# A decoder layer on eight cores: the opening, both query groups and the second recurrence put into another order of tiles

## The chip, the cores and the metric

The kernel runs on the eight cores of one Trainium2 chip. A core has engines with queues of their own: TensorE (PE in the profile; its weight loads are PEld), VectorE (DVE), ScalarE (ACT), GpSimd (POOL) and SyncE (SP), which here only issues transfers. They wait for each other by semaphores. The metric is the device time of the slowest core, in microseconds (us). The median of three runs is given, and one execution was profiled.

## The reference

One step of a decoder layer, on 512 prompt tokens and on 8 sequences of 8 new tokens:

```
mod = silu(c) @ w_ada + b_ada                      # six vectors of 2048: sh1 sc1 gt1 sh2 sc2 gt2
hn  = rmsnorm(x, g_norm1) * (1 + sc1) + sh1
q, k, v, xl, gl = split(hn @ w_in)                 # 1024 columns each
attn = stick_breaking(rmsnorm(q), rmsnorm(k), v)   # samples: also 1024 cached keys in pages
xc  = causal_conv4(xl)
r, i = sigmoid(xc @ w_a + b_a), sigmoid(xc @ w_x + b_x)      # block by block, 8 blocks of 128
log_a = -8 * r * softplus(-lam);  h = scan(exp(log_a), sqrt(1 - exp(2 log_a)) * i * xc)
x   = x + gt1 * (concat(attn, h * gelu(gl)) @ w_out)
hn2 = rmsnorm(x, g_norm2) * (1 + sc2) + sh2
ug, uv = split(causal_conv3(hn2 @ w_up))           # 6144 each
y   = x + gt2 * ((gelu(ug) * uv) @ w_down)
```

## The kernel before

**Work of a core.** Every core runs the same program on the prompt rolled to its place. It has 64 prompt tokens of its own, 2 ahead of them for the convolutions, and the 8 tokens of one sample sequence: 74 rows. Only xl, k and v are computed for all 512 prompt tokens on every core (the recurrence and the keys need them). All weights, 330.5 MB with the small loads, stream through every core.

**Tiles.** The weights come as 296 tiles ("units") of 1.05 MB, 128 x 4 x 512 float32, into a ring of buffers `raw`: five (`FIXED`), a sixth until the second xl group has ended, and nine from `START2` on, after the last part of the second gate group (gl 1, part 3). SyncE asks for them in order, each as soon as its buffer's last reader is done. At unit `C_ALL_AT` it also asks for c_all, the conditioning vector spread out for VectorE.

**Kinds of units.** `ada`: a tile of w_ada multiplied on TensorE, 8 products of which c_act is the small side (L663). `col`: a tile of w_ada by columns (w_ada_cols), multiplied and summed by two VectorE operations (L1170, L1171), groups 12 to 19, 32 tiles. `q`, `gl`, `out`, `up`, `down`: products of the 74 rows. `xl`, `k`, `v` (`WIDE`): each group has four parts, each part is one tile, and each tile is worked on in four quarters over 512 tokens. All but ada and col are exact to two terms: ScalarE copies a tile rounded to `w_hi` (L905, a ring of three) and VectorE subtracts it to get `w_lo` (L1177); TensorE multiplies both.

**The order.** `make_plan` writes out one list of units, quarters and small steps, and every engine walks it with `each`, doing its own share. `later(n, step)` puts a step n quarters or units behind the present one; `fill` puts ada ("a") or col ("c") tiles behind a part as the strings `FILLS` say. So the plan before has: 24 ada tiles and the first norm's steps among them; the four parts of xl 0 as `XL_AT` says, with twelve more ada tiles between and behind them; q 0; xl 1, with heads of the first recurrence beside it; q 1 with two ada tiles behind each part, and k 0 with a column and an ada tile behind each; v 0, k 1, v 1 with two column tiles behind each part; gl 0 and gl 1 with an ada tile behind each; out; four ada tiles (group 23); up; down.

**The recurrence** of one head takes seven steps: conv0 (ScalarE's first tap of the convolution, xc), conv (VectorE's three taps), gate_r and gate_i (TensorE's L798, ScalarE's sigmoids lru_r and lru_i), coef (lru_m), root (two ScalarE activations), scan (VectorE). The sigmoid and the exponential stand in different tables of ScalarE.

**The split ahead.** This rule of `each` places the splits of the next tiles:

```
q = entry[1][3]
if u + 1 < len(UNITS) and UNITS[u + 1][0] == "col":
    split_to(u + min(q + 1 + (eng is nc.scalar), 3))
else:
    split_to(u + LEAD)
```

So behind a part that a column tile follows, the engine splits up to three units ahead in the course of the quarters; otherwise two units ahead.

## Time and profile before

| | before |
|---|---|
| median of three runs | 1210.11 us (1196.49 to 1213.09) |
| profiled execution | 1214.08 us, span 1212.5 us on core 1, the slowest |
| span of the cores | 1190.6 to 1212.5 us |
| busy: TensorE, VectorE, ScalarE, GpSimd | 89%, 64%, 52%, 13% |
| moved | 330.54 MB, mean 273 GB/s |

The span is that of the profiled execution, from its first to its last instruction; times in the rows are counted from its start. The granted clock (PEclk) is a share of TensorE's full 2.4 GHz, and the DMA share is the mean busy share of the core's 16 DMA engines. Stretches of the program are cut at the end of the last product of a tile: the 24 conditioning tiles end at 101.0, xl 0 at 189.1, q 0 at 202.4, xl 1 and what stands behind it at 269.7, q 1 and its ada tiles at 319.9, k 0 at 383.4, v 1 at 629.2, gl 1 at 685.2, out and the last ada tiles at 751.2.

### The profile page before, as it was taken

The page shows a single profiled execution, that of the slowest core. Times are in us where ns is not written, and L with a number is a line of the kernel's source. Part 1 is how long each engine was busy: PE and PEld are TensorE (multiplying, and loading weights), DVE is VectorE, ACT ScalarE, POOL GpSimd, SP SyncE. Part 2 cuts the span into 40 slices and gives each one's busy share as a digit, 9 for nine tenths or more (in the row PEclk, how much of TensorE's full clock was granted, in tenths as well). Part 3 has the DMA queues.
Part 4 walks back from the last instruction along what each step waited for, and adds up shares of the span by engine and source line. Part 5 has one row for each costly group of instructions (what it writes and reads, how often), then busy time and mean ns, then how long its engine had stood idle before and what let it go on. Part 6 is the DMA issues. An engine that isn't in the chain of part 4 may idle for free.

```text
span 1212.5 us, 15070 instructions; the slowest of 8 cores (1190.6 to 1212.5 us)
## 1 busy us (share of the span) xinstructions
PE 1082.3 (89%) x4948; PEld 688.0 (57%) x4948; DVE 775.9 (64%) x897; ACT 627.2 (52%) x714; POOL 163.1 (13%) x114
## 2 busy tenths in 40 slices
PE   2778888997799999999997897799999999999997
PEld 0424466664467776778764564466655555555554
DVE  0034146773767555756564575799988888987776
ACT  1244163555543212212234664598878778766564
POOL 0000000000001111000000000057734443100000
PEclk9976989997899877988899899799999999999999
DMA  9997995477666564554459899999999999999995
GB/s 288 337 336 264 281 308 174 141 225 243 216 200 211 181 192 167 205 199 183 155 215 325 283 332 342 333 336 341 330 339 341 335 335 339 336 337 335 335 336 193
DMA packets 47580, 330.54 MB, mean 273 GB/s; under 512 B 5656, under 2 KB 5912, under 8 KB 8976
## 3 DMA queue, kind: packets, MB, share of 16 engines
q1 hardware_dynamic: 42912, 312.64, 76.9%
q0 software_dynamic: 3440, 11.61, 3.1%
q10 hardware_dynamic: 1152, 5.32, 1.4%
q8 instruction: 42, 0.69, 0.2%
q14 instruction: 34, 0.28, 0.1%
HBM read 328.14 MB, written 1.41 MB: 272 GB/s over the span
## 4 chain that ended last, share of the span: by engine, by line
PE 51%; DMA 35%; issue 5%; ACT 4%; DVE 4%; SPq 0%; ACTq 0%; DVEq 0%
PE ps L692 13%; PE ps L676 12%; DMA raw<-w_down_t 9%; DMA raw<-w_in_t 9%; DMA raw<-w_up_t 9%; PE ps L691 7%; PE ps L680 7%; DMA raw<-w_ada_t 6%; ACT w_hi L905 3%; PE ps L663 2%; DVE w_lo L1177 2%; PE ps L717 2%; PE ps L839 2%; PE ps L708 2%; PE ps L798 1%
## 5 line engine op out<-in xcount | busy, mean ns | idle before, releaser
L1177 DVE TENSOR_TENSOR w_lo<-raw,w_hi 128x2048 fp32r<-128x2048 f32 x200 | 457.1, 2291 | 197.3 <-ACT w_hi L905 192.3
L905 ACT ACTIVATE w_hi<-raw 128x2048 fp32r<-128x2048 f32 x200 | 382.7, 1915 | 278.9 <-DMA raw<-w_in_t 158.5
L676 PE MATMUL ps<-w_hi,hn 128*74 128x512 f32 x896 | 233.9, 404 | 12.2 <-DVE hn L1461 6.9
L676 PEld LDWEIGHTS ps<-w_hi,hn 128*74 128x74 f32 x896 | 128.4, 147 | 92.4 <-issue 24.1
L692 PE MATMUL ps<-hn,w_hi 128*128 128x512 f32 x512 | 133.3, 416 | 10.4 <-ACT w_hi L905 6.5
L680 PE MATMUL ps<-w_lo,hn 128*74 128x512 f32 x448 | 124.0, 399 | 7.8 <-DVE w_lo L1177 7.6
L692 PEld LDWEIGHTS ps<-hn,w_hi 128*128 128x128 f32 x512 | 100.4, 199 | 44.7 <-issue 21.7
L663 PE MATMUL ps<-raw,c_act 128*2 128x512 f32 x512 | 78.7, 704 | 45.0 <-DMA raw<-w_ada_t 34.2
L1553 POOL COPY upb<-fvec 128x8 f32<-128x8 f32 x24 | 98.9, 4129 | 130.1 <-DVE uc L1475 117.5
L1170 DVE SCALAR_TENSOR_TENSOR junk<-raw,c_all 128x2048 bf16<-128x2048 f32 x32 | 73.3, 2291 | 40.5 <-DMA raw<-w_ada_cols 34.9
L676 PE MATMUL ps<-w_hi,gated 128*74 128x512 f32 x384 | 97.0, 395 | 0.7 <-ACT w_hi L905 0.3
L680 PEld LDWEIGHTS ps<-w_lo,hn 128*74 128x74 f32 x448 | 62.6, 145 | 56.3 <-issue 23.9
L927 ACT ACTIVATE ev<-ps 74x512 f32<-74x512 f32 (+2 forms) x58 | 33.8, 583 | 80.9 <-PE ps L663 50.1
L676 PEld LDWEIGHTS ps<-w_hi,gated 128*74 128x74 f32 x384 | 53.5, 143 | 36.0 <-issue 6.0
L1171 DVE SCALAR_TENSOR_TENSOR w_lo<-raw,c_all 128x2048 fp32r<-128x2048 f32 x32 | 73.2, 2287 | 0.0
L691 PE MATMUL ps<-w_hi,hn 128*128 128x512 f32 x256 | 66.6, 416 | 0.0
L692 PE MATMUL ps<-hn,w_lo 128*128 128x512 f32 x256 | 65.4, 405 | 0.0
L680 PE MATMUL ps<-w_lo,gated 128*74 128x512 f32 x192 | 53.3, 399 | 8.6 <-DVE w_lo L1177 8.1
L691 PEld LDWEIGHTS ps<-w_hi,hn 128*128 128x128 f32 x256 | 50.4, 199 | 13.9 <-issue 2.1
L692 PEld LDWEIGHTS ps<-hn,w_lo 128*128 128x128 f32 x256 | 49.4, 194 | 13.2 <-issue 0.3
L663 PEld LDWEIGHTS ps<-raw,c_act 128*2 128x2 f32 x512 | 8.3, 82 | 82.1 <-issue 81.3
L1202 DVE TENSOR_TENSOR mod<-ps,vec 128x8 f32<-128x8 f32 x16 | 2.6, 164 | 81.3 <-PE ps L782 81.3
(237 smaller groups left out, 1064.6 us busy)
## 6 DMA issues: line engine op xcount, KB each, us to landing
raw<-w_up_t SPq DMA_DIRECT2D x96, 1024.0 KB, 21.4
raw<-w_ada_t SPq DMA_DIRECT2D x64, 1024.0 KB, 15.6
raw<-w_down_t SPq DMA_DIRECT2D x48, 1024.0 KB, 22.8
raw<-w_in_t SPq DMA_DIRECT2D x40, 1024.0 KB, 10.4
raw<-w_ada_cols SPq DMA_DIRECT2D x32, 1024.0 KB, 10.4
raw<-w_out_t SPq DMA_DIRECT2D x16, 1024.0 KB, 18.2
...
```

The source lines that it names most:

```text
L663: ins = pe.matmul(ps[32 * j:32 * j + 2, BANK[kind, g], :], c_act[:, KK * part + j, :], raw[SLOT[u]][:, j, :], start=begin, stop=last)
L676: pe.matmul(out, standing(kind, k, n), hi[:, j, :], start=begin and j == 0 and n == 0, stop=False)
L680: ins = pe.matmul(out, standing(kind, k, 0), lo[:, j, :], start=False, stop=last and j == KK - 1)
L691: return pe.matmul(ps[:, b, :], hn[:, n, k, P * b:P * b + P], w[:, j, :], **flags)
L692: return pe.matmul(ps[:, b, :], w[:, j, P * b:P * b + P], hn[:, n, k, 0:SEQ], **flags)
L708: pe.matmul(ps[0:2 * NS, 4, :], hs[:, KK * part + j, :], hi[:, j, :], start=part == 0 and j == 0, stop=False)
L905: act.activation(high_of(u)[:], raw[SLOT[u]][:], ACT.Copy).then_inc(sem("hi_made"), 1)
L927: act.activation(ev[e % EV][0:n, :], ps[0:n, BANK[kind, g], :], ACT.Copy).then_inc(sem("taken_by_act"), 1)
L1170: dve.scalar_tensor_tensor(junk[:], flat(raw[SLOT[u]]), 1.0, flat(c_all[:, 0]), ALU.mult, ALU.mult, accum_out=mod[:, m, 0:1])
L1171: dve.scalar_tensor_tensor(flat(w_lo[SLOT[u]]), flat(raw[SLOT[u]]), 1.0, flat(c_all[:, 1]), ALU.mult, ALU.mult, accum_out=mod[:, m, 1:2]). ...
L1177: dve.tensor_tensor(w_lo[SLOT[u]][:], raw[SLOT[u]][:], high_of(u)[:], ALU.subtract).then_inc(sem("lo_made"), 1)
L1553: pool.tensor_copy(upb[n % 4][:, :, QN:SB], fvec[:, F_ST + 2 * MT * G:F_ST + 2 * MT * (G + 1)].rearrange("p (t w) -> p t w", w=2)) \
```

## The change

The list of units is put into another order, and the small steps with it.

- **Opening.** x is asked for by SyncE ahead of all weights (before: by ScalarE). ScalarE squares x as before, VectorE adds the squares up in one buffer (`add_squares`), and TensorE makes two ones-products instead of 32. A first list of 39 tiles is written out: 32 ada tiles, four more, and three of q 0; the four parts of xl 0 follow its tiles 14, 22, 30 and 39. c_all is asked for at unit 34. The masks, the query scale and the page indices are set up later, and GpSimd takes up its gate weights after the first norm.
- **Middle.** q 1 follows q 0 directly, ahead of xl 1. The second recurrence (heads 4 to 7) runs beside k 0, a head every three quarters; the first runs beside the query tiles and xl 1, a head every four instead of six. Behind each part of k 0 stand two ada tiles; behind each part of v 0, k 1 and v 1 two column tiles and an ada tile.
- **Columns.** Groups 12 to 18 are column tiles, 28 of them; group 19 becomes four ada tiles. No ada tiles are left between out and up. A column tile as filler no longer counts as a tick for steps that are due.

**TensorE, in the opening, before.** The names: c_act products are ada tiles, ev0 and con a turn of finished strips, hn with w_hi or w_lo a part of xl 0, hs the rows of the samples.

```order
L663 MATMUL ps<-raw2,c_act 2x512 x4
L782 MATMUL ps<-con,ev0 128x2 x4
L663 MATMUL ps<-raw3,c_act 2x512 x4
L663 MATMUL ps<-raw4,c_act 2x512 x4
L663 MATMUL ps<-raw10,c_act 2x512 x4
L692 MATMUL ps<-hn,w_hi0 128x512 x16
L782 MATMUL ps<-con,ev1 128x2 x4
L692 MATMUL ps<-hn,w_hi0 128x512 x16
L708 MATMUL ps<-w_hi0,hs 16x512 x4
L692 MATMUL ps<-hn,w_lo0 128x512 x16
L717 MATMUL ps<-w_lo0,hs 8x512 x4
```

The first part stands behind the 24 ada tiles. Now, again TensorE around the first part:

```order
L669 MATMUL ps<-raw4,c_act 2x512 x4
L669 MATMUL ps<-raw10,c_act 2x512 x4
L669 MATMUL ps<-raw0,c_act 2x512 x4
L787 MATMUL ps<-con,ev0 128x2 x4
L669 MATMUL ps<-raw1,c_act 2x512 x4
L698 MATMUL ps<-hn,w_hi0 128x512 x32
L714 MATMUL ps<-w_hi0,hs 16x512 x4
L698 MATMUL ps<-hn,w_lo2 128x512 x16
L723 MATMUL ps<-w_lo2,hs 8x512 x4
L669 MATMUL ps<-raw3,c_act 2x512 x4
L669 MATMUL ps<-raw4,c_act 2x512 x4
```

The first part now stands behind 14 ada tiles, and more ada tiles follow it.

**ScalarE beside k 0, before.** lru_* and xc are the recurrence's, `w_hi<-raw` is the split of a tile.

```order
L978 ACTIVATE lru_r<-ps,vec 128x524
L987 ACTIVATE lru_i<-ps,vec 128x524
L991 ACTIVATE lru_m<-lru_r,c8 128x524
L992 ACTIVATE lru_a<-lru_r,c8 128x524
L993 ACTIVATE lru_r<-lru_a 128x524
L905 ACTIVATE w_hi0<-raw0 128x2048
L972 ACTIVATE xc1<-xlp,vec 128x524
L998 ACTIVATE lru_m<-lru_m,least 128x524
L999 ACTIVATE lru_m<-lru_m 128x524
L978 ACTIVATE lru_r<-ps,vec 128x524
L905 ACTIVATE w_hi1<-raw3 128x2048
L987 ACTIVATE lru_i<-ps,vec 128x524
```

Splits stand among a head's activations. Now:

```order
L981 ACTIVATE lru_r<-ps,vec 128x524
L990 ACTIVATE lru_i<-ps,vec 128x524
L994 ACTIVATE lru_m<-lru_r,c8 128x524
L995 ACTIVATE lru_a<-lru_r,c8 128x524
L996 ACTIVATE lru_r<-lru_a 128x524
L975 ACTIVATE xc1<-xlp,vec 128x524
L907 ACTIVATE w_hi2<-raw4 128x2048
L1001 ACTIVATE lru_m<-lru_m,least 128x524
L1002 ACTIVATE lru_m<-lru_m 128x524
L981 ACTIVATE lru_r<-ps,vec 128x524
```

The split of the next part of k 0 stands behind gate_i's whole sequence and the next head's first tap.

**ScalarE at the end of out, before.** ev is a copy of finished strips, sq2 the squares of x2, rs2 and hn2 the second norm.

```order
L927 ACTIVATE ev0<-ps 74x512
L1102 ACTIVATE sq2<-x2 128x296 x3
L905 ACTIVATE w_hi2<-raw6 128x2048
L905 ACTIVATE w_hi0<-raw7 128x2048
L927 ACTIVATE ev1<-ps 98x512
L1107 ACTIVATE rs2<-ps,eps 128x74
L1109 ACTIVATE rs2<-rs2 128x74
L1113 ACTIVATE hn2<-h2 128x592 x2
```

Two splits of up tiles and the strips of the last ada group (98 rows) stand ahead of rs2. Now:

```order
L907 ACTIVATE w_hi2<-raw0 128x2048
L929 ACTIVATE ev1<-ps 74x512
L1105 ACTIVATE sq2<-x2 128x296
L907 ACTIVATE w_hi0<-raw1 128x2048
L929 ACTIVATE ev0<-ps 74x512
L1105 ACTIVATE sq2<-x2 128x296 x3
L1110 ACTIVATE rs2<-ps,eps 128x74
L1112 ACTIVATE rs2<-rs2 128x74
L1116 ACTIVATE hn2<-h2 128x592 x2
```

The splits stand ahead of the last squares, and rs2 follows these directly.

The diff, cut to what orders the work:

```diff
-LRU_TICKS = (0, 1, 3, 4, 6, 7, 8)
+LRU_TICKS = ((2, 4, (0, 1, 3, 4, 6, 7, 8)), (1, 3, (0, 1, 2, 3, 4, 4, 5)))
-C_ALL_AT = 40
-COLS = tuple(range(12, 20))
+C_ALL_AT = 34
+COLS = tuple(range(12, 19))
-FILLS = {"first": "a", "q0": "", "q1": "aa", "xl1": "ca", "k0": "ca", "v0": "cc", "k1": "cc", "v1": "cc", "gl0": "a", "gl1": "a"}
-XL_AT = (23, 27, 33, 35)
+FILLS = {"q0": "", "q1": "", "xl1": "cs", "k0": "ss", "v0": "cca", "k1": "cca", "v1": "cca", "gl0": "a", "gl1": "a"}
...
     def fill(kinds):
         for kind in kinds:
-            if rest[kind]:
-                unit(*rest[kind].pop(0))
+            if rest["c" if kind == "c" else "a"]:
+                unit(*rest["c" if kind == "c" else "a"].pop(0), ticks=kind == "a")
...
+    first = [(w * 4 + g, part) for g in range(4) for w in range(2) for part in range(KT // KK)]
+    first += [rest["a"].pop(0)[1:] for part in range(KT // KK)] + [("q", 0, part) for part in range(3)]
+    for k in range(KT):
+        now("xsq", k)
+    for n, u in enumerate(first):
+        unit(*(u if u[0] == "q" else ("ada",) + u))
+        if n == 0:
+            now("xsum")
+            now("norm1")
+        if n == 1:
+            now("lru_setup")
+        if 2 <= n < 10:
+            now("xn", 2 * n - 4)
+            now("xn", 2 * n - 3)
+        if n >= 8 and n % 8 < 3:
+            hidden_steps(n // 8 - 1, n % 8)
+        if n in (13, 21, 29, 38):
+            unit("xl", 0, n // 8 - 1)
+    now("c_all")
...
     def lru(g):
         for i in range(4):
-            n, t = 4 * g + i, 2 + 6 * i
-            for at, step in zip(LRU_TICKS, ("conv0", "conv", "gate_r", "gate_i", "coef", "root", "scan")):
+            begin, apart, ticks = LRU_TICKS[g]
+            n, t = 4 * g + i, begin + apart * i
+            for at, step in zip(ticks, ("conv0", "conv", "gate_r", "gate_i", "coef", "root", "scan")):
                 later(t + at, step, n)
...
     lru(0)
     queries(0, FILLS["q0"])
+    queries(1, FILLS["q1"])
     wide("xl", 1)
     lru(1)
-    queries(1, FILLS["q1"])
     wide("k", 0)
     keys(0)
...
-                bank[kind, g] = 4 if kind != "ada" or u >= START2 and g % 2 else 5
+                bank[kind, g] = 5 if (kind, g) == ("q", 0) or kind == "ada" and (u < START2 or g % 2 == 0) else 4
...
             def _(sync):
+                for n in range(4):
+                    sync.dma_start(x[:, 4 * n:4 * n + 4, :], x_d[:, 4 * n:4 * n + 4, :]).then_inc(sem(f"x_loaded{n}"), 16)
...
-                def xsq_sum(k):
-                    if k == 0:
-                        pe.wait_ge(sem("con_loaded"), 16)
-                    pe.wait_ge(sem("xsq_ready"), k + 1)
+                def xsq_sum(_):
+                    pe.wait_ge(sem("con_loaded"), 16)
+                    pe.wait_ge(sem("xsq_added"), KT - 1)
                     for c in range(2):
-                        ins = pe.matmul(ps[:, c, 0:CH], ones, xsq[k % 2][:, CH * c:CH * c + CH], start=k == 0, stop=k == KT - 1)
+                        ins = pe.matmul(ps[:, c, 0:CH], ones, squares[:, CH * c:CH * c + CH])
...
+                def add_squares(k):
+                    if k == 0:
+                        return
+                    dve.wait_ge(sem("xsq_ready"), k + 1)
+                    if k > 1:
+                        dve.wait_ge(sem("xsq_added"), k - 1)
+                    dve.tensor_tensor(squares[:, 0:T], squares[:, 0:T], xsq[k % 2][:, 0:T], ALU.add).then_inc(sem("xsq_added"), 1)
```

## Rows read from the trace of the kernel before

**Rows 1.** Stretches: us from:to, length, busy us (instructions), PEclk, DMA share, GB/s

```profile
core 1: us, PE busy (x) PEld busy (x) DVE busy (x) ACT busy (x) POOL busy (x), PEclk, DMA share, GB/s
60.00:101.00 41.00, 30.03 (x152) 10.05 (x150) 12.20 (x28) 18.01 (x38) 0.00 (x0) 0.68 1.00 336
101.00:189.10 88.10, 74.30 (x352) 48.56 (x352) 29.58 (x47) 35.90 (x52) 0.00 (x0) 0.88 0.80 255
189.10:202.40 13.30, 12.47 (x58) 8.03 (x58) 8.29 (x9) 6.94 (x5) 0.00 (x0) 1.00 0.75 226
202.40:269.70 67.30, 63.88 (x290) 44.56 (x289) 50.41 (x76) 34.86 (x39) 1.61 (x3) 1.00 0.62 196
269.70:319.90 50.20, 33.70 (x157) 17.47 (x157) 25.32 (x46) 26.29 (x29) 1.07 (x2) 0.77 0.80 253
319.90:383.40 63.50, 63.17 (x287) 44.44 (x288) 43.93 (x66) 33.19 (x39) 4.31 (x4) 0.99 0.56 179
383.40:629.20 245.80, 240.00 (x1094) 185.73 (x1094) 154.41 (x165) 57.34 (x85) 21.43 (x17) 0.88 0.54 188
629.20:685.20 56.00, 46.41 (x249) 27.69 (x248) 22.54 (x28) 24.38 (x31) 2.49 (x4) 0.91 0.91 305
751.20:1212.50 461.30, 425.30 (x1848) 249.55 (x1848) 384.66 (x391) 340.34 (x346) 128.54 (x72) 0.98 0.97 327
```

**Rows 2.** The page's chain that ended last, by engine, shares of the span

```profile
PE 51%; DMA 35%; issue 5%; ACT 4%; DVE 4%; SPq 0%; ACTq 0%; DVEq 0%
```

**Rows 3.** Timeline of TensorE: start, length, instruction, count, idle before and its releaser

```profile
104.10 6.29 PE L692 MATMUL ps<-hn,w_hi 128*128 128x512 f32 x16 [3.25 <-ACT w_hi L905]
...
361.61 1.05 PE L798 MATMUL ps<-xc,wg 128*128 128x262 f32 x4
...
369.12 7.70 PE L692 MATMUL ps<-hn,w_hi 128*128 128x512 f32 x32
...
382.31 1.04 PE L663 MATMUL ps<-raw,c_act 128*2 128x512 f32 x8
```

**Rows 4.** Waits from 269.7 to 319.9 us: total us, times, longest

```profile
PE ps L798 <- ACT lru_r L978: 6.3, 2, 4.8
```

**Rows 5.** The weight transfers of SyncE's queue (L625)

```profile
DMA to landing us min/median/max: 6.0/17.3/33.5
```

**Rows 6.** Timeline of ScalarE and of VectorE around one recurrence head

```profile
235.02 0.70 ACT L987 ACTIVATE lru_i<-ps,vec 128x524 f32<-128x524 f32 x1 [1.70 <-PE ps L798]
...
236.56 1.28 ACT L992 ACT_TABLE_LOAD   x1
237.85 0.73 ACT L992 ACTIVATE lru_a<-lru_r,c 128x524 f32<-128x524 f32 x1
238.68 0.64 ACT L993 ACTIVATE lru_r<-lru_a 128x524 f32<-128x524 f32 x1
239.23 0.81 ACT L972 ACTIVATE xc<-xlp,vec 128x524 f32<-128x524 f32 x1
...
239.42 0.70 DVE L1296 SCALAR_TENSOR_TENSOR lru_m<-lru_r,lru_m 128x524 f32<-128x524 f32 x1 [0.38 <-ACT lru_r L993]
...
242.80 0.76 DVE L1290 SCALAR_TENSOR_TENSOR xc<-xlp,vec,xc 128x524 f32<-128x524 f32 x1
...
246.61 0.17 DVE L1310 COPY h_own<-lru_i 128x8 f32<-128x8 f32 x1
```

**Rows 7.** Waits from 383.4 to 629.2 us: total us, times, longest

```profile
DVE junk L1170 <- DMA raw<-w_ada_cols: 34.9, 9, 7.1
```

**Rows 8.** Timeline of TensorE and ScalarE from 744 to 768 us

```profile
746.42 3.79 PE L879 MATMUL ps<-sq,con 128*128 128x74 f32 x32
...
755.11 1.91 ACT L905 ACTIVATE w_hi<-raw 128x2048 fp32r<-128x2048 f32 x1 [0.56 <-DMA raw<-w_up_t]
...
757.40 0.32 ACT L1107 ACTIVATE rs<-ps,eps 128x74 f32<-128x74 f32 x1
...
766.36 1.96 PE L676 MATMUL ps<-w_hi,hn 128*74 128x512 f32 x4 [6.87 <-DVE hn L1461]
```

**Rows 9.** Costliest groups: line, operation, count, then busy us, mean ns of one, idle

```profile
L1171 DVE SCALAR_TENSOR_TENSOR w_lo<-raw,c_all 128x2048 fp32r<-128x2048 f32 x32 | 73.2, 2287 | 0.0
```

More of the change, by code:

```diff
@@ L118, in make_plan @@
     plan, due = [], []
+    whole, scales = set(), {(mod_kind(g), g) for g in range(16, 20)}
     def later(n, step, i=0):
@@ L132, in tick, with unit @@
         due[:] = [d for d in due if d[0] > 0]
-    def unit(kind, g, part):
+    def unit(kind, g, part, ticks=True):
         plan.append(("unit", kind, g, part))
@@ L139, in unit @@
                 tick()
-        elif kind != "col":
+        elif ticks:
             tick()
@@ L148, in unit @@
                 later(1, "a1", g - 4)
-            if kind in ("ada", "col") and g == 19:
+            whole.add((kind, g))
+            if (kind, g) in scales and scales <= whole:
                 later(2, "mods")
@@ L163, in flush, with hidden_steps @@
         due.clear()
-    def norm_steps(n):
-        for k in range(KT):
-            if n == 4 + k // 2:
-                now("xsq", k)
-            if n == 5 + k // 2:
-                now("xsum", k)
-            if n == 13 + k:
-                now("xn", k)
-            hn = 16 + k if k < 8 else 17 + k if k < 12 else 33 + k % 4 // 2
-            if n == hn + 1:
-                now("hnlo", k)
-            if n == hn:
-                now("hnf", k)
-        if n == 13:
+    def hidden_steps(s, n):
+        if n < 2:
+            now("hnf", 4 * s + 2 * n)
+            now("hnf", 4 * s + 2 * n + 1)
+        if n:
+            now("hnlo", 4 * s + 2 * n - 2)
+            now("hnlo", 4 * s + 2 * n - 1)
+    first = [(w * 4 + g, part) for g in range(4) for w in range(2) for part in range(KT // KK)]
+    first += [rest["a"].pop(0)[1:] for part in range(KT // KK)] + [("q", 0, part) for part in range(3)]
+    for k in range(KT):
+        now("xsq", k)
+    assert len(first) == 39
+    for n, u in enumerate(first):
+        unit(*(u if u[0] == "q" else ("ada",) + u))
+        if n == 0:
+            now("xsum")
             now("norm1")
-        if n == 14:
+        if n == 1:
             now("lru_setup")
-        if n == 35:
-            now("c_all")
-    first = [(w * 4 + g, part) for g in range(4) for w in range(2) for part in range(KT // KK)]
-    for n in range(36):
-        if n < len(first):
-            unit(mod_kind(first[n][0]), *first[n])
-        else:
-            fill(FILLS["first"])
-        norm_steps(n)
-        if n in XL_AT:
-            unit("xl", 0, XL_AT.index(n))
+        if 2 <= n < 10:
[6 more added lines that the diff above has]
+    now("c_all")
     def wide(kind, g):
@@ L201, in lru @@
         for i in range(4):
-            n, t = 4 * g + i, 2 + 6 * i
-            for at, step in zip(LRU_TICKS, ("conv0", "conv", "gate_r", "gate_i", "coef", "root", "scan")):
+            begin, apart, ticks = LRU_TICKS[g]
+            n, t = 4 * g + i, begin + apart * i
+            for at, step in zip(ticks, ("conv0", "conv", "gate_r", "gate_i", "coef", "root", "scan")):
                 later(t + at, step, n)
     def queries(g, fills):
-        for part in range(KT // KK):
+        for part in range(0 if g else 3, KT // KK):
             unit("q", g, part)
@@ L527, in build_program @@
         sb("rest_of_ring", [P, 16])
-        xsq = [a_, i_]
+        xsq, squares = [a_, i_], r_
         rs1, hn_f = r_, [xc[0], m_, xc[1], a_, i_]
@@ L1151, in _ @@
                 dve.memset(eps[:], EPS).then_inc(sem("eps_set"), 1)
-                dve.wait_ge(sem("vec_loaded"), 16)
-                dve.wait_ge(sem("con_loaded"), 16)
-                dve.tensor_scalar(gqs[:], vcol("gq"), SCALE, None, ALU.mult)
-                dve.wait_ge(sem("pt_loaded"), 16)
-                dve.tensor_scalar(idx[:], pt[:], float(P), const("row", 1), ALU.mult, ALU.add).then_inc(sem("idx_ready"), 1)
                 def low(u):
@@ L1273, in lru_setup @@
                 def lru_setup(_):
+                    dve.wait_ge(sem("vec_loaded"), 16)
+                    dve.wait_ge(sem("con_loaded"), 16)
+                    dve.tensor_scalar(gqs[:], vcol("gq"), SCALE, None, ALU.mult)
+                    dve.wait_ge(sem("pt_loaded"), 16)
+                    dve.tensor_scalar(idx[:], pt[:], float(P), const("row", 1), ALU.mult, ALU.add).then_inc(sem("idx_ready"), 1)
                     ch.link(dve.memset(xlp[:], 0.0))
@@ L1498, in _ @@
                 pool.dma_start(pt[:], pt_d).then_inc(sem("pt_loaded"), 16)
+                pool.wait_ge(sem("rs1_ready"), 1)
                 for n in range(NL):
```

14 lines of the change are left out of this document (6 added, 8 removed).

## The prediction

> **What bounds the kernel now.** Read the stretches first [rows 1]. From 751 us to the end the DMA share is 0.97 at 327 GB/s: the weights of up and down arrive one 1.05 MB tile every 3.1 to 3.2 us, and nothing before them can shorten that. From 629 to 685 it is near that limit too (0.91). Between 101 and 629 us it is not: 188 GB/s in the long middle. There TensorE is busy 63.2 of 63.5 us (first keys) and 240.0 of 245.8 us (v0, k1, v1), so it sets the pace; the chain of waits over the whole span agrees, with 51% on PE and 35% on DMA [rows 2]. One middle stretch differs: from 269.7 to 319.9 TensorE works only 33.7 of 50.2 us and its granted clock is 0.77, between its levels of 1.2 and 2.4 GHz; the longest item there is a gate product (L798) waiting for ScalarE's lru_r [rows 1, 4]. That stretch holds the four tiles of q1, eight conditioning tiles and most of recurrence heads 2 to 5.
>
> So the time is: when does the last gate tile (gl 1, part 3) finish, now G = 685.2, plus a DMA-bound rest of 1212.5 - 685.2 = 527.3 us. The profiled execution took 1214.08 us, 1.6 more than its span; the median of the three runs is 0.9967 of it. I add up against the profiled one and scale at the end.
>
> **Opening, up to the first xl1 part (202.4 now).** New order: x is asked for ahead of the weights, on the same queue; the squares are added up on VectorE while weights arrive; four parts of xl0 stand nine tiles apart. None of the 30 ones-products removed (32 become 2) was on the path: before 101 us the stream is at 336 GB/s and share 1.00 [rows 1]. Before the fourth part can start, 43 tiles, x (4.3 MB), c_all (2.1) and small loads (1.1) must land: 52.6 MB, 157 us at 336 GB/s, and some 5 us of start, 162. Behind each part the stream runs dry: a part takes 13.2 us at full clock (369.12 to 382.31), its first 16 products 6.29 instead of 3.85 us (half of 7.70) after thin work [rows 3], and the high split before it 1.9 [rows 8], so 17.7 to 18.7 us, while the five other buffers fill in 15.6. A new request needs at least 6.0 us to land [rows 5], I take 7; so 7 us idle for each of three parts, except that c_all (6.3 us of stream) now stands behind the third: 15 us. Start of the fourth part 162 + 15 + 2, its end 196. Then five query tiles at 13.3/4 us each [rows 1], 16.6, and 2.4 for turns, a norm and a gate: 215, with q1 done. Bounds: 205 (parts at full clock, idle 3 us each) to 225.
>
> The rule that speaks against cutting a group up is in the Trainium skill, "TensorE: Matmul & The Clock Gate", section "HAM oscillation": dense work separated by waits restarts cold each time, so do it contiguously. The trace agrees for a start: 6.29 us for the first 16 products after thin work [rows 3]. Without that effect the opening would end about 10 us earlier.
>
> **xl1 (67.3 now).** Nearly the same list (two turns and norms, seven or eight gates of 1.05 us [rows 3], four conditioning tiles), a head every four quarters instead of six. But k0 now follows directly, and its first product waits until VectorE has copied xl1 out of banks 0 to 3, behind the third head's coef: an estimate of 3.6 us from the order, and 1 for the extra gate [rows 3]. 72. Bounds 67 and 76.
>
> **The q1 stretch (50.2 now) goes.** Its tiles are in the 215; its eight conditioning tiles move to k0.
>
> **k0 (63.5 now).** TensorE's own work: four parts 52.8, eight conditioning tiles 8.3, eight gates 8.3, three turns 3, together 72.4. Now four heads run beside it, one per three quarters. One turn of the chain is measured [rows 6]: lru_i sigmoid at 235.0, table load 1.28, th ready 239.3, coef to 240.7, next head's conv to 243.6, scan and copies to 246.8, 11.8 us; gate_r after the conv, a quarter, and gate_i close the loop at 14 to 15. TensorE has 72.4/4 = 18 us of work for each head, so the chain alone would fit. What does not fit is the high split. Before, a column tile followed each part, and ScalarE split the next part in the middle of this one. Now conditioning tiles follow, and the split stands behind the head's activations at the very end: after gate_i come 4.3 us of lru_i work and 0.8 of the next head's first tap [rows 6], then 1.9 of split [rows 8], 7.0, against 2.0 of conditioning tiles on TensorE. Step by step down the order I get waits of 5.4, 3.8, 2.9 (gate_r7 for its conv), 2.3 and 3.6 (k0 copied out only after scan 7): 18. Bounds 0 and 30; the old stretch of the same chain beside thin tiles lost 16.5 [rows 1], so 18 it is. k0: 90.
>
> By the Trainium skill, "ScalarE: Activation LUTs", section "What ACT_TABLE_LOAD costs", a switch of tables is about 2.66 us with its drain. Here the load is 1.28 us and the next activation starts 0.01 us after it [rows 6], so by the row no more is charged; by the page eight switches would add some 11 us to this stretch.
>
> **v0, k1, v1 (245.8 now).** Twelve conditioning tiles more (19, 20, 21): 1.04 us each at full clock [rows 3], nearly double at half, granted clock here 0.88: 15. Three turns: 3. The next part's split is late here too, since the third filler is a conditioning tile: where ScalarE waits for a short product after the last quarter (kn, o, the copy-out) I count 2.7, 1.5, 2.7 and so on, 7 in all (bounds 0 and 20). VectorE's column tiles: 4 (see the second rival). Sum 275. VectorE still has six column groups of four tiles in this stretch, so dropping one of eight relieves it of nothing here.
>
> **gl0, gl1:** the same alternation, ada 22 and 23 in place of 21 and 22: 56. G' = 215 + 72 + 90 + 275 + 56 = 708.
>
> **Rest.** Four tiles fewer remain (ada 23): 4 x 3.14 = 12.6 us of stream. But those tiles covered a chain: today x2's sum starts at 746.4, ScalarE takes it up at 757.4 only, because the splits of the first two up tiles stand before it and wait for their weights, and up starts at 766.4 [rows 8]. Afterwards up starts some 6.5 us earlier relative to G, with all nine buffers full some 6 us before that, so about half of the saving is lost: -6.5 (bounds 0 and -12.6). 527.3 - 6.5 = 520.8. Span 708 + 521 = 1229, time 1230.6, scaled 1227.
>
> **Rivals.** (1) Faster: TensorE is far enough ahead that the chain and late splits hide (-18, -11), and the opening reaches its lower bound (-10): 1188. For it: in k0 today TensorE idles 0.3 us in all [rows 1]. Against: today a head has six quarters there, not three. (2) Slower: VectorE's columns. The first column tile of a part is now requested only when the previous part ends; it lands 7 us later and costs 2 x 2.29 us [rows 9], so VectorE reaches that moment's short steps 11 to 12 us in. TensorE's page-value product needs the bank that olo frees, at 5 to 6 us in. Where that happens TensorE loses 5.7 us and falls to the lower clock for some 3.4 more; at three parts of k1 and v1 27 us, less the 4 counted: 1250. It decides as soon as VectorE is over 5 us behind; today its column waits already sum to 34.9 us, 7.1 the longest [rows 7], yet TensorE hardly waits. (3) The opening does not do what it says: each part runs at the low clock throughout, 26 instead of 15.7 us; stream idle grows by 10 each: 1227 + 35 = 1262.
>
> **Numbers.** Forecast 0.50, rival 1 0.20, rival 2 0.25, rival 3 0.05. The likeliest case alone spans 1205 to 1240. The range leaves out the best half of rival 1 and the upper part of 2 and all of 3: 1190 to 1250. About 2% is what a measurement of this kernel can tell from no change, 1186 to 1234: faster 0.08 (the best part of rival 1), same 0.59, slower 0.33.
>
> **What would show it.** First xl1 product near 215 with q1 done; waits of TensorE on w_hi of 2 to 5 us at each k0 part and a clock well under 0.99 there; v0 starting near 377; last gate tile near 708; a dip of the DMA share as up begins. I am wrong if k0 runs in about 73 us, or if the stream never pauses behind the first parts.

## The result, and the profile of the changed kernel

The changed kernel takes 1249.5 us (median of four runs, 1248.2 to 1252.7) against 1209.9 before: ratio 1.0353, interval 1.0273 to 1.0433. It is slower by some 40 us where 17 were forecast. Its profiled execution has a span of 1248.1 us on core 1. Executions in which the cores of one half of the chip ran at a visibly lower clock than the others are longer and are left out of every ratio.

The stretches of the changed kernel, cut like those of before at the end of a tile: the cut first group, q 1 with the end of q 0, xl 1, k 0, v 0 to v 1, gl 0 and gl 1. Columns as in [rows 1].

```profile
core 1: us, PE busy (x) PEld busy (x) DVE busy (x) ACT busy (x) POOL busy (x), PEclk, DMA share, GB/s
87.00:197.70 110.70, 85.96 (x429) 48.54 (x422) 31.92 (x48) 39.43 (x62) 0.00 (x0) 0.85 0.86 285
197.70:219.30 21.60, 17.77 (x75) 10.82 (x74) 13.04 (x15) 16.25 (x12) 0.00 (x0) 0.92 0.61 201
219.30:289.90 70.60, 65.45 (x294) 45.09 (x293) 45.87 (x71) 39.70 (x45) 2.15 (x4) 1.00 0.48 155
289.90:390.30 100.40, 78.79 (x344) 54.41 (x344) 41.43 (x88) 41.55 (x50) 1.61 (x3) 0.90 0.40 129
390.30:671.20 280.90, 257.97 (x1207) 190.53 (x1208) 154.79 (x166) 61.89 (x94) 28.57 (x21) 0.88 0.59 208
671.20:729.00 57.80, 47.94 (x255) 28.98 (x254) 24.91 (x30) 25.26 (x30) 1.00 (x2) 0.91 0.90 309
```

Set beside the prediction's terms (us):

| stretch | before | predicted | measured | miss |
|---|---|---|---|---|
| opening, with q 1 in the new one | 202.4 | 215 | 219.3 | +4.3 |
| xl 1 | 67.3 | 72 | 70.6 | -1.4 |
| q 1 on its own | 50.2 | 0 | 0 | 0 |
| k 0 | 63.5 | 90 | 100.4 | +10.4 |
| v 0 to v 1 | 245.8 | 275 | 280.9 | +5.9 |
| gl 0, gl 1 | 56.0 | 56 | 57.8 | +1.8 |
| rest | 527.3 | 520.8 | 519.1 | -1.7 |

The rows are of the slowest core. On the eight cores of that execution k 0 took 100.0 to 100.6 us (before 62.9 to 64.1), but v 0 to v 1 took 271 to 281 (before 229 to 246): there a few microseconds between two single cores say little.

Up to the last gate tile, TensorE's busy time is nearly that of before; the two executions, from the start to that tile, before first:

```profile
0.00:685.20 685.20, 593.82 (x2778) 398.74 (x2778) 348.67 (x470) 247.02 (x332) 32.87 (x36) 0.90 0.70 231
```

```profile
0.00:729.00 729.00, 598.87 (x2797) 397.76 (x2798) 341.68 (x470) 249.17 (x335) 35.30 (x36) 0.88 0.66 223
```

Busy 5 us more, idle 130.1 instead of 91.4. So of the loss of 43.8 us to this point 38.7 is TensorE waiting. In k 0 its idle time went from 0.3 to 21.6 us and in v 0 to v 1 from 5.8 to 22.9, while the 16.5 of the old q 1 stretch are gone. The chain of waits says it in shares (compare [rows 2]): ScalarE and VectorE have 9% and 8% of the chain, before 4% each.

```profile
PE 48%; DMA 26%; ACT 9%; DVE 8%; issue 8%; SPq 0%; ACTq 0%; DVEq 0%
```

The waits of TensorE in k 0, 289.9 to 390.3 us (total, times, longest):

```profile
PE ps L698 <- ACT w_hi L907: 12.0, 3, 5.3
...
PE ps L698 <- DVE xlp L1185: 4.0, 1, 4.0
PE ps L803 <- DVE xc L1301: 3.3, 1, 3.3
```

The first is the late split. One instance, ScalarE's timeline and then TensorE's: lru_i is ready to be taken at 312.62, then come the table load, the exponential, the square, the next head's first tap, and the split last; the part's products start at 319.57 and are slow to begin with, 10.08 us for 32 of them against 7.70 in [rows 3]. The granted clock is 0.50 from 319.6 to 324.5 us, the lower of the two levels (1.2 GHz), and 0.97 in the 5 us after.

```profile
312.62 0.70 ACT L990 ACTIVATE lru_i<-ps,vec 128x524 f32<-128x524 f32 x1 [1.68 <-PE ps L803]
313.42 0.73 ACT L994 ACTIVATE lru_m<-lru_r,c 128x524 f32<-128x524 f32 x1
314.15 1.28 ACT L995 ACT_TABLE_LOAD   x1
315.45 0.73 ACT L995 ACTIVATE lru_a<-lru_r,c 128x524 f32<-128x524 f32 x1
316.27 0.64 ACT L996 ACTIVATE lru_r<-lru_a 128x524 f32<-128x524 f32 x1
316.82 0.81 ACT L975 ACTIVATE xc<-xlp,vec 128x524 f32<-128x524 f32 x1
317.53 1.89 ACT L907 ACTIVATE w_hi<-raw 128x2048 fp32r<-128x2048 f32 x1
...
319.57 10.08 PE L698 MATMUL ps<-hn,w_hi 128*128 128x512 f32 x32 [5.27 <-ACT w_hi L907]
```

The other two late splits, TensorE only, each with 16 products for which dense work needs some 4.0 us:

```profile
342.98 6.58 PE L698 MATMUL ps<-hn,w_hi 128*128 128x512 f32 x16 [4.16 <-ACT w_hi L907]
...
372.86 5.40 PE L698 MATMUL ps<-hn,w_hi 128*128 128x512 f32 x16 [2.54 <-ACT w_hi L907]
```

In v 0 to v 1 (390.3 to 671.2 us) TensorE hardly waited before; now its two longest rows are

```profile
PE ps L697 <- ACT w_hi L907: 8.5, 3, 3.5
PE ps L859 <- DVE mix L1376: 5.4, 1, 5.4
```

The second is in part 2 of k 1, which takes 31.9 us, before 23.5. VectorE's and TensorE's timelines there: a column tile (two operations of 2.29 us) runs ahead of the small copy mix, which frees the bank that the page-value product L859 wants.

```profile
545.89 2.29 DVE L1167 SCALAR_TENSOR_TENSOR junk<-raw,c_all 128x2048 bf16<-128x2048 f32 x1 [1.87 <-DMA raw<-w_ada_cols]
...
548.11 2.29 DVE L1168 SCALAR_TENSOR_TENSOR w_lo<-raw,c_all 128x2048 fp32r<-128x2048 f32 x1
...
550.32 0.22 DVE L1376 TENSOR_TENSOR mix<-ps,mix 128x66 fp32r<-128x66 f32 x1
...
551.17 6.97 PE L859 MATMUL ps<-zc,page 128*128 128x8 f32 x32 [5.44 <-DVE mix L1376]
```

### The profile page after: what moved, and what is told of

Read it like the earlier page. It is cut to its first block, busy times and chain, and to the rows that moved or that the text cites. A ratio compares the mean times of both kernels' runs of the same rounds, so it can differ in the third digit from the quotient of the medians.

```text
span 1248.1 us, 15039 instructions; the slowest of 8 cores (1230.7 to 1248.1 us)
## 1 busy us (share of the span) xinstructions
PE 1080.5 (87%) x4928; PEld 688.0 (55%) x4928; DVE 768.4 (62%) x896; ACT 628.3 (50%) x716; POOL 171.9 (14%) x114
## 4 chain that ended last, share of the span: by engine, by line
PE 48%; DMA 26%; ACT 9%; DVE 8%; issue 8%; SPq 0%; ACTq 0%; DVEq 0%
PE ps L682 12%; PE ps L698 11%; DMA raw<-w_down_t 9%; DMA raw<-w_up_t 7%; PE ps L686 7%; PE ps L697 7%; DMA raw<-w_ada_t 4%; ACT w_hi L907 3%; DMA raw<-w_ada_cols 3%; DMA raw<-w_in_t 2%; PE ps L669 2%; DVE w_lo L1174 2%; DVE w_lo L1168 2%; PE ps L723 1%; PE ps L714 1%
## 5 line engine op out<-in xcount | busy, mean ns | idle before, releaser
L682 PE MATMUL ps<-w_hi,hn 128*74 128x512 f32 x896 | 233.4, 404 | 19.7 <-DVE hn L1472 7.8
L698 PE MATMUL ps<-hn,w_hi 128*128 128x512 f32 x512 | 144.9, 443 | 19.1 <-ACT w_hi L907 15.2
L698 PEld LDWEIGHTS ps<-hn,w_hi 128*128 128x128 f32 x512 | 108.7, 216 | 58.0 <-issue 32.4
L1565 POOL COPY upb<-fvec 128x8 f32<-128x8 f32 x24 | 108.9, 4544 | 124.4 <-DVE uc L1486 111.7
L686 PEld LDWEIGHTS ps<-w_lo,hn 128*74 128x74 f32 x448 | 63.5, 146 | 53.4 <-issue 20.3
L1167 DVE SCALAR_TENSOR_TENSOR junk<-raw,c_all 128x2048 bf16<-128x2048 f32 x28 | 64.2, 2291 | 39.1 <-DMA raw<-w_ada_cols 35.7
L697 PE MATMUL ps<-w_hi,hn 128*128 128x512 f32 x256 | 76.6, 463 | 8.5 <-ACT w_hi L907 8.5
L929 ACT ACTIVATE ev<-ps 74x512 f32<-74x512 f32 (+2 forms) x59 | 34.3, 581 | 97.5 <-PE ps L669 69.8
L697 PEld LDWEIGHTS ps<-w_hi,hn 128*128 128x128 f32 x256 | 57.1, 227 | 27.7 <-issue 13.9
L1168 DVE SCALAR_TENSOR_TENSOR w_lo<-raw,c_all 128x2048 fp32r<-128x2048 f32 x28 | 64.0, 2287 | 0.0
## 6 DMA issues: line engine op xcount, KB each, us to landing
raw<-w_ada_t SPq DMA_DIRECT2D x68, 1024.0 KB, 12.1
```

Source lines behind the costliest of these rows:

```text
L682: pe.matmul(out, standing(kind, k, n), hi[:, j, :], start=begin and j == 0 and n == 0, stop=False)
L686: ins = pe.matmul(out, standing(kind, k, 0), lo[:, j, :], start=False, stop=last and j == KK - 1)
L697: return pe.matmul(ps[:, b, :], hn[:, n, k, P * b:P * b + P], w[:, j, :], **flags)
L698: return pe.matmul(ps[:, b, :], w[:, j, P * b:P * b + P], hn[:, n, k, 0:SEQ], **flags)
L929: act.activation(ev[e % EV][0:n, :], ps[0:n, BANK[kind, g], :], ACT.Copy).then_inc(sem("taken_by_act"), 1)
L1167: dve.scalar_tensor_tensor(junk[:], flat(raw[SLOT[u]]), 1.0, flat(c_all[:, 0]), ALU.mult, ALU.mult, accum_out=mod[:, m, 0:1])
```

## The experiments

All ratios are to the kernel before, measured on the same chip together with the run. Its median there was between 1201 and 1214 us, so ratios compare better than times. Stages come from one profiled execution, and the same opening ended q 1 between 218.4 and 223.9 us in different ones, so a stage start can be off by 5 us; lengths of stages agree better.

**Half by half.** First the new opening in front of the old middle, where the constants and the place of queries(1) go back:

```diff
-LRU_TICKS = ((2, 4, (0, 1, 3, 4, 6, 7, 8)), (1, 3, (0, 1, 2, 3, 4, 4, 5)))
+LRU_TICKS = ((2, 5, (0, 1, 3, 4, 6, 7, 8)), (2, 6, (0, 1, 3, 4, 6, 7, 8)))
-COLS = tuple(range(12, 19))
+COLS = tuple(range(12, 20))
-FILLS = {"q0": "", "q1": "", "xl1": "cs", "k0": "ss", "v0": "cca", "k1": "cca", "v1": "cca", "gl0": "a", "gl1": "a"}
+FILLS = {"q0": "", "q1": "aa", "xl1": "ca", "k0": "ca", "v0": "cc", "k1": "cc", "v1": "cc", "gl0": "a", "gl1": "a"}
-    queries(1, FILLS["q1"])
     wide("xl", 1)
     lru(1)
+    queries(1, FILLS["q1"])
```

> The changed kernel's opening (list of 39 tiles, squares added on VectorE, x ahead of the weights) in front of the middle of the kernel before (q 1 with its ada tiles behind xl 1, 32 column tiles, the old fills and heads; the first recurrence's heads five ticks apart, since three query tiles are gone from its start). In the changed kernel q 0 ended at 200.5 us and in the one before at 202.4. My theory: the cut opening costs nothing, the loss is made in k 0 and later: 1204 to 1214 us, q 0 done near 200. Rival: the cut group costs (cold starts, dry stream): 1222 or more.

Ratio 1.0026 (0.9993 to 1.0060). q 0 ended at 202.6 us, before at 202.4. Then the other half, the kernel before with LRU_TICKS, COLS, FILLS, the order of calls and the bank rule of the changed one:

> The opening of the kernel before (36 ada tiles with xl 0 among them, old norm) with the whole middle of the changed one (both query groups ahead of xl 1, second recurrence beside k 0, 28 column tiles, new fills, ada 19 on TensorE, nothing between out and up). My theory: all of the loss is here: 1245 to 1256 us, k 0 again about 100 us and v 0 to v 1 about 280. Rival (the opening has a part of the loss): under 1238.

Ratio 1.0393 (1.0310 to 1.0476); k 0 took 97.8 us on the slowest core (94 to 98 on the eight, after a longer xl 1) and v 0 to v 1 280.9, near the changed kernel. The loss is in the middle, the opening costs nothing that could be measured.

**k 0.** Two ways to have the split earlier. A column tile again behind each part of k 0:

```diff
-COLS = tuple(range(12, 19))
+COLS = tuple(range(12, 20))
-"k0": "ss"
+"k0": "cs"
```

> The changed kernel with a column tile and an ada tile behind each part of k 0 in place of two ada tiles, so 32 column tiles again. ScalarE then splits the next part in the middle of the present one. My theory (late split): TensorE's waits for w_hi in k 0 go (12.0 us) with the low clock they bring (6) and four ada tiles' work (4): k 0 about 79 us, the time 1225 to 1232. Rival (the heads' own chain, three quarters each, is the bound): k 0 stays at 92 or more and the time at 1240 or more. A third: VectorE, with 4.6 us more for each part, holds up the heads: k 0 about 95.

Ratio 1.0208 (1.0129 to 1.0287), k 0 84.9 us on the slowest core and 80.4 to 83.0 on six of the eight, where 79 had been expected; the time, 1236 us, stopped 4 us above the expected range's end. And the rule of `each` alone, for ScalarE:

```diff
                     q = entry[1][3]
-                    if u + 1 < len(UNITS) and UNITS[u + 1][0] == "col":
+                    wide_next = next((v for v in range(u + 1, len(UNITS)) if halved(UNITS[v][0])), u)
+                    if eng is nc.scalar and q >= 2 and wide_next <= u + len(FIXED) - 1:
+                        split_to(max(wide_next, u + LEAD))
+                    elif u + 1 < len(UNITS) and UNITS[u + 1][0] == "col":
```

> The changed kernel with one rule added: from the third quarter of a wide part on, ScalarE splits the next tile that is to be split, whatever stands between. Nothing else moves. My theory: waits for w_hi vanish, 12.0 us in k 0 and 8.5 and 1.3 in v 0 to v 1, with some 8 us of low clock: 1222 to 1232 us, k 0 about 84. Rival (head chain is the bound in k 0, and the stretch v 0 to v 1 is TensorE's own work of 258 us): the waits move to other lines, the time is 1243 or more.

Ratio 1.0230 (1.0162 to 1.0298), 13 us below the changed kernel by the medians. k 0 and v 0 to v 1 of this run:

```profile
292.60:380.50 87.90, 78.04 (x345) 52.67 (x345) 42.43 (x89) 43.13 (x51) 1.61 (x3) 0.90 0.47 147
380.50:651.70 271.20, 253.88 (x1206) 187.78 (x1206) 153.85 (x166) 58.40 (x88) 27.21 (x19) 0.89 0.60 215
```

TensorE's waits for w_hi are gone from k 0, which is 12.5 us shorter. Nearly all of that is idle time, 21.6 to 9.9 us; the busy time fell only from 78.8 to 78.0, and the granted clock of the stretch is still 0.90. The products behind the splits are fast now, but slow ones stand behind waits that are left: behind one of 2.38 for ScalarE's lru_r, and behind one of 3.28 for a conv.

```profile
316.80 7.70 PE L701 MATMUL ps<-hn,w_hi 128*128 128x512 f32 x32
...
343.13 6.00 PE L701 MATMUL ps<-hn,w_hi 128*128 128x512 f32 x16
...
358.85 2.09 PE L806 MATMUL ps<-xc,wg 128*128 128x262 f32 x4 [3.28 <-DVE xc L1304]
360.87 3.60 PE L672 MATMUL ps<-raw,c_act 128*2 128x512 f32 x16
```

In v 0 to v 1 (263 to 271 us on the eight cores) the ten microseconds are spread over parts; the clearest is part 2 of v 0, 23.1 to 18.4. The two stretches gave back 22 us and the time only 13: by the medians of the cores, from the first product of out to the end took 521.5 us here and 513.9 in the changed kernel. What made that difference is not shown. The time stopped 4 us above the expected range's end.

**Heads further apart.** The second recurrence spread over k 0, its ada tiles counted as ticks, once with the changed kernel's split and once with the early one:

```diff
-(1, 3, (0, 1, 2, 3, 4, 4, 5))
+(1, 5, (0, 1, 2, 3, 4, 4, 5))
-"k0": "ss"
+"k0": "aa"
```

> The changed kernel with the second recurrence's heads five ticks apart, where the ada tiles of k 0 count as ticks too (24 in all): the heads spread over all of k 0 instead of one for every three quarters. The rule of the split is the changed kernel's. If the late split alone makes k 0 long, little changes: a split still waits its turn behind a head's activations, 1243 to 1252 us. If the chain of a head (11.8 us in the trace before, with gates and conv some 15) squeezed into three quarters does it, k 0 falls from 100 us to about 85: 1230 to 1237.

Ratio 1.0403 (1.0369 to 1.0438).

> The same spread of heads, and ScalarE's split of the next tile from the third quarter on, as in the run with the early split (which left k 0 at 88 us, 78 of them busy, clock 0.90). If the heads' density is what is left there, k 0 comes down to 75 to 80 us and the time to 1226 to 1231; if what is left is something else, it stays at 1234 to 1238.

Ratio 1.0377 (1.0345 to 1.0409). Both slower, k 0 at 112.8 and some 112 us. Neither theory had that: with an ada tile as a tick, a head's gate product can stand 1 us behind its conv instead of a quarter, and TensorE waits for VectorE. In k 0 of the second run the waits of L806 for xc add up to 17.9 us, 3.6 with the early split alone. The test with heads four apart on another base (below, the order alone) shows the same:

```diff
-(1, 3, (0, 1, 2, 3, 4, 4, 5))
+(1, 4, (0, 1, 2, 3, 4, 4, 5))
-"k0": "cs"
+"k0": "ca"
```

> The kernel of the run with the order alone (1.0080, k 0 83.1 us) with the heads beside k 0 four ticks apart and its ada tiles counted as ticks, 20 in all. Two steps of a head can then fall a single ada tile (1 us) apart, which cost in the run with heads five apart. If density is what costs: k 0 74 to 78 us and the time 1212 to 1217. If the two steps that stand too close cost as much: k 0 83 or more, 1222 to 1230.

Ratio 1.0253 (1.0202 to 1.0304), k 0 97.5 instead of 83.1 us. Its waits in k 0 (309 to 406.5 us) name the cause; on its base the same row has 6.6:

```profile
PE ps L803 <- DVE xc L1301: 19.6, 3, 8.9
```

So the density of the heads was never tested free of this; what the three runs show is that time between two steps of a chain counts, not ticks.

**Table loads.** Heads 4 to 7 with the sigmoid in place of the exponential and the logarithm, so that their recurrence's values are not the right ones:

```diff
-ch.link(act.activation(a_[:], r_[:], ACT.Exp, scale=c8[:, 1, n:n + 1]))
+ch.link(act.activation(a_[:], r_[:], ACT.Exp if n < 4 else ACT.Sigmoid, scale=c8[:, 1, n:n + 1]))
```

and likewise both activations of `root`.

> The changed kernel in which heads 4 to 7 of the recurrence use the sigmoid where the exponential and the logarithm stood, so ScalarE switches no table beside k 0 (this leaves out the right values of the recurrence there; everything else is computed). In the trace of the changed kernel the eight table loads beside k 0 take 1.28 us each, and TensorE waits for a split that stands behind them. If only the load itself counts (1.28 us, half of them on the path from gate_i to the split, the other half ahead of lru_r): k 0 falls from 100 by 5 to 8 us and the time to 1241 to 1245. If they hide in ScalarE's idle time: 1247 to 1252. By the Trainium skill, ScalarE: Activation LUTs, section What ACT_TABLE_LOAD costs, a switch is about 2.66 us with its drain, which would make it up to 15 us.

Ratio 1.0251 (1.0221 to 1.0282), 1244.4 us. k 0:

```profile
294.40:383.30 88.90, 75.36 (x348) 50.97 (x344) 41.51 (x88) 33.25 (x45) 2.50 (x4) 0.94 0.46 147
```

> The same with the early split (which alone had k 0 at 88 us, with 78 us of products and waits for VectorE's conv and copies). If ScalarE's chain is what is left, k 0 falls to 80 to 84 us and the time to 1228 to 1232. If what is left is VectorE's share (conv, scan, copies of xl 1 and of the turns), it stays at 87 and 1234 to 1238.

Ratio 1.0134 (1.0113 to 1.0154), 1229.2 us, k 0 82.4 us:

```profile
291.80:374.20 82.40, 75.48 (x349) 51.32 (x345) 43.71 (x89) 34.98 (x46) 2.49 (x4) 0.94 0.48 157
```

One load is left in the stretch, the one ahead of the first of these heads. Without the other seven k 0 is 11.5 us shorter, more than the 5 to 8 expected, and 5.5 with the early split. In the first run the splits come earlier too, since they stand behind the loads: TensorE's waits for w_hi fell from 12.0 to 6.6 us. ScalarE's chain is a second part of k 0's length. What remains, 82 us for some 72 of work, has waits of 3.9 us for VectorE's copy of xl 1 out of the banks and 1.9 for a conv.

**The order alone.** The changed kernel with q 1's two ada tiles, a column tile in k 0, two column tiles in v 0 to v 1, and ada 23 after out:

```diff
-COLS = tuple(range(12, 19))
+COLS = tuple(range(12, 20))
-FILLS = {"q0": "", "q1": "", "xl1": "cs", "k0": "ss", "v0": "cca", "k1": "cca", "v1": "cca", "gl0": "a", "gl1": "a"}
+FILLS = {"q0": "", "q1": "ss", "xl1": "cs", "k0": "cs", "v0": "cc", "k1": "cc", "v1": "cc", "gl0": "a", "gl1": "a"}
```

> The kernel of the run with the new opening alone (ratio 1.0026), with one more part of the change: both query groups ahead of xl 1 (q 1 keeps its two ada tiles behind each part), the second recurrence beside k 0, a head every three quarters. k 0 has a column and an ada tile behind each part, v 0 to v 1 two column tiles, ada 23 stands between out and up. If the order is what costs: k 0 about 86 us as in the run with columns in k 0, 1222 us or more. If the order is worth what it saves (the stretch of q 1 shorter than 50 us by as much as k 0 is longer) and the ada tiles in v 0 to v 1 cost: 1208 to 1216.

Ratio 1.0080 (1.0052 to 1.0108). q 1 with its eight ada tiles took 26.7 us in place of 50.2, a gain of 23.5; xl 1 took 76.8 (+9.5) and k 0 83.1 (+19.6). That is the promised saving, and where it goes: in sum +5.6 us, which agrees with the 0.5% between this run and the opening alone. (On the slowest cores the last gate tile ended at 692.5 us, with the old order behind the new opening at 692.1. But on that core of the latter the clock of gl 0 and gl 1 was 0.76, and by the medians of the cores out began at 689.4 and 679.8.) The time, 1222.7 us, lies at the bound from which the order was said to cost; what it costs is small.

**The ada tiles of v 0 to v 1.**

```diff
-"v0": "cca", "k1": "cca", "v1": "cca"
+"v0": "cc", "k1": "cc", "v1": "cc"
```

> The changed kernel without the ada tile behind each part of v 0, k 1 and v 1; the twelve tiles left come between out and up. The stretch v 0 to v 1 then has the work of before. Prediction's terms: 15 us of products, 3 of turns, 7 of late splits, 4 of columns: it falls from 281 to about 252 us. If an ada tile costs TensorE only its products, it falls by 15, to 266. The time: twelve tiles more at the end, 3.1 us each, less the dry spell of 12 us as up begins: 1249 - 29 + 25 = 1245 by the first, 1259 by the second.

Ratio 1.0348 (1.0304 to 1.0392). The stretch:

```profile
393.90:646.00 252.10, 240.62 (x1094) 186.31 (x1094) 156.80 (x165) 61.00 (x91) 25.02 (x19) 0.87 0.63 185
```

Twelve tiles cost 28.8 us in this stretch (280.9 - 252.1; 27 by the medians of the cores), 2.4 each, of which the products are 1.04 to 1.9. The tail became longer by 553.7 - 519.1 = 34.6 us. In sum nothing within the interval: the stretch came out as by the prediction's terms, the time at 1257 us and not at 1245.

**The column tiles of k 1.** With the early split:

```diff
-"xl1": "cs", "k0": "ss", "v0": "cca", "k1": "cca"
+"xl1": "ccs", "k0": "css", "v0": "cca", "k1": "a"
```

> The changed kernel with the early split, and with the eight column tiles of k 1 moved ahead, one more behind each part of xl 1 and one behind each of k 0; k 1 keeps its ada tile. The early split alone was at 1.0230, part 2 of k 1 at 28.9 us. If VectorE's column tile holds up the page-value product there (the prediction's second rival, at one place): part 2 of k 1 falls to 22 to 25 us, the stretch v 0 to v 1 from 271 to about 264, and the time to 1226 to 1231, unless the columns beside k 0 cost more there than the 88 us of the early split. If the page-value product's own work fills the part: 28 to 30 us as before and 1234 to 1240.

Ratio 1.0167 (1.0123 to 1.0211). Part 2 of k 1 took 19.7 us, with the early split alone 28.9; v 0 to v 1 259.1 instead of 271.2, k 0 100.1 instead of 87.9. The page-value product in part 2 starts with no wait, and runs in 3.63 us instead of 6.97:

```profile
545.84 3.63 PE L862 MATMUL ps<-zc,page 128*128 128x8 f32 x32
```

So VectorE's column tile is the cause there, the second rival's mechanism at one place.

On this core k 0 seems to take all of it back, and part of that is the core. Over the same 32 dense products of k 0 its granted clock was 0.81 and they took 8.69 us; on core 4 it was 1.00 and they took 7.70. By the medians of the eight cores k 0 is 93.7 us (early split 88.2), v 0 to v 1 249.3 (263.7) and xl 1 73.0 (70.6): a net gain of some 6 us, as the ratios have it, though their intervals overlap. What k 0 lost is again VectorE's column tile, now ahead of a conv. On core 4 TensorE's waits for a conv are 14.0 us, with the early split 3.6:

```profile
PE ps L806 <- DVE xc L1304: 14.0, 4, 5.5
```

One instance, VectorE and then TensorE:

```profile
322.95 2.29 DVE L1170 SCALAR_TENSOR_TENSOR junk<-raw,c_all 128x2048 bf16<-128x2048 f32 x1 [9.87 <-DMA raw<-w_ada_cols]
...
325.17 2.29 DVE L1171 SCALAR_TENSOR_TENSOR w_lo<-raw,c_all 128x2048 fp32r<-128x2048 f32 x1
...
330.76 0.76 DVE L1304 SCALAR_TENSOR_TENSOR xc<-xlp,vec,xc 128x524 f32<-128x524 f32 x1
...
331.67 2.09 PE L806 MATMUL ps<-xc,wg 128*128 128x262 f32 x4 [4.98 <-DVE xc L1304]
```

**The last four ada tiles.** Back between out and up:

```diff
-"gl1": "a"
+"gl1": ""
```

> The changed kernel with ada 23 back where it was before, between out and up (nothing behind the parts of gl 1). In the changed kernel's trace the DMA share is 0.39 from 800 to 820 us: the stream stands still for some 12 us as up begins, with all buffers full. If the stream bounds everything from gl 1 on, these four tiles fill that gap: 8 to 12 us faster than the changed kernel, 1237 to 1242. If they only move, the time stays at 1247 to 1252. (The prediction had valued the reverse step at -6.5 us, which would make this one slower: 1254 to 1258.)

Ratio 1.0456 (1.0417 to 1.0496), 12 us slower than the changed kernel by ratio; the expectation had the wrong sign, and the prediction's term for this step, 6.5 us, the right one and half the size. gl 0 and gl 1 took 53.5 us instead of 57.8 although four tiles fewer are in them, and in out TensorE then waits for the last heads' results (690 to 800 us):

```profile
PE ps L682 <- DVE mix L1335: 10.5, 2, 5.3
```

This fits a chain of the attention heads that sets the pace there, with the tiles beside it; no run took the chain away. The dry spell as up begins is real in the changed kernel (DMA share 0.21), but smaller than what the tiles save by being early:

```profile
800.00:812.00 12.00, 4.51 (x11) 2.74 (x12) 9.04 (x15) 3.52 (x5) 0.00 (x0) 0.50 0.21 90
```

Does that hold for four more? In the kernel before, and behind the new opening, `"gl1": "aa"`:

> The kernel before with ada 23 behind the parts of gl 1, where it has two ada tiles then and none between out and up. In the changed kernel the reverse step cost 12 us, and its gate tile ended no earlier: the attention heads' chain sets the pace of gl 1, and the tiles lay beside it. If that holds here: 1198 to 1204 us. If gl 1 is bound by the stream here (its DMA share was 0.91), the tiles only move: 1207 to 1212.

Ratio 1.0075 (1.0049 to 1.0102): no gain, rather a small loss, above both expectations.

> The new opening with the old middle, and ada 23 behind the parts of gl 1 as in the run before this. The opening alone was at 1.0026 of the kernel before, so this one should be at the other's time within 5 us: 1198 to 1206 us if the four tiles hide in gl 1, 1210 to 1216 if they only move.

Ratio 1.0089 (1.0057 to 1.0120). In the first of the two gl 0 and gl 1 hold twelve ada tiles, and take 66.5 us:

```profile
631.90:698.40 66.50, 54.31 (x299) 31.67 (x302) 23.88 (x32) 25.89 (x36) 2.49 (x4) 0.87 0.86 304
```

Twenty tiles at 3.3 us each is the stream's pace nearly: the four tiles moved and did not hide, and a dry spell appeared as up begins. Eight ada tiles fit beside the heads' chain, twelve do not.

**Together.** The columns in k 0, the early split and ada 23 after out:

> Three repairs of the changed kernel together: a column tile in place of one ada tile behind each part of k 0 (32 column tiles again), the early split, and ada 23 between out and up. The first two each gave about 13 us alone but remove the same wait, so they don't add in k 0; in v 0 to v 1 only the early split acts. Sum: 13 + 3 + 8 to 12 below 1249: 1221 to 1226 us. Were all three to add, 1212.

Ratio 1.0235 (1.0205 to 1.0264), 1237 us where 1221 to 1226 had been expected. By the medians of the cores k 0 took 80.7 us, as with the columns alone (81.2), and v 0 to v 1 267.8, near the early split (263.7). The third edit gave nothing: gl 0 and gl 1 became 7 us shorter and what is behind them 13 longer. No version tried was faster than the kernel before.

## Why the prediction was wrong

The direction and the named mechanism (the late split beside k 0) held and the size did not: 40 us against 17, at the very end of the range. The step that failed is the sum for k 0, which put nothing for the low clock behind each wait. Of the 19 us between 1229 and 1248.1 in the span, k 0 has 10.4, v 0 to v 1 5.9, the opening 4.3.

- **k 0, the main miss.** The sum was 72.4 us of work and 18 of waits. Measured are 78.8 of busy time and 21.6 of idle time. The waits came nearly as listed, 5.3, 4.2, 3.3 and 2.5 us for 5.4, 3.8, 2.9 and 2.3. Two more are in the stretch, 4.0 for VectorE's copy of xl 1, which the prediction had charged to xl 1, and 2.4 for ScalarE's lru_r; the fifth of the list, 3.6 behind the last scan, is not. The larger part of the miss, 6.4 us, is busy time: the work, put slightly too high, ran at a granted clock of 0.90. The prediction named a clock "well under 0.99" as a sign to look for and left it out of the sum, though its own rows had the price (6.29 for 3.85 us of products after thin work, [rows 3]). The products behind the three late splits alone were 6.4 us slower than dense ones. Yet taking these waits away gave back 12.5 us, hardly more than the waits themselves (12.0): slow products then stood behind other waits.
- **Chain of a head.** "The chain alone would fit" in 18 us of TensorE's work failed: without seven of the table loads k 0 fell by 11.5 us, with the split early still by 5.5. The prediction had the load in the chain's length and took the chain to be hidden.
- **v 0 to v 1.** The terms for the twelve tiles add up to 29 us, and taking the tiles away gave 28.8. Another 6 us are not in the sum: without the tiles the stretch took 252.1 against 245.8 before, most of it in part 0 of v 0 (30.0 against 25.6), behind the last part of k 0. The second rival was right in kind at one of its three places, part 2 of k 1, and between forecast and rival in size: 4 us had been counted and 27 named, and taking the column tiles from k 1 gave 12.1 in this stretch. That the time came out at this rival's 1250 is luck: more than half of the miss is in k 0, of which the rival says nothing.
- **The opening.** xl 0 ended at 197.7, forecast 196. The stream idled 0.14 of 110.7 us, 15.5, forecast 15. The query tiles took 21.6 us where 19 were charged. A part of the cut group does start slowly: the first 32 products of its first part, at 71.95 us, took 9.37 us against 7.70 at full clock. That work cut up by waits starts cold each time stands in the Trainium skill, "TensorE: Matmul & The Clock Gate", section "HAM oscillation", and these rows agree. Yet the new opening as a whole cost nothing measurable. That the stream hides the slow start is argued from its DMA share, 0.86 up to 219.3 us, and not shown by a run.
- **xl 1, gl and rest.** 70.6 us where 72 were forecast; 57.8 and 519.1, forecast 56 and 520.8. The reason given for the rest (up starts earlier, the stream dries up) is in the trace. But the rest is less certain than the agreement looks: with the same tiles behind the gate tiles it was some 8 us longer in the run with the early split.
- **Rivals.** The first (waits hide) is refuted by k 0. The third (the opening at low clock) did not come.

In ratios, one after the other, the change is made up of: the opening +0.3%; the order of q 1 and the second recurrence +0.5%; twelve ada tiles in v 0 to v 1 in place of eight in q 1 and four after out +1.3%; two ada tiles instead of a column and an ada tile behind the parts of k 0 +1.5%. The last two are differences of ratios measured at different times and uncertain by about 0.8% and 1.1%, so their order is not sure; the first two lie near the noise.

What stays open: why twelve ada tiles in v 0 to v 1 cost 2.4 us each, twice their products at full clock, engine by engine; and why the part behind the gate tiles differs by some 8 us between runs with the same tiles there.
